# Two V rows of every prompt unit added by VectorE in a two-layer decoder step with expert retrieval

## The diff under test

Of each of the 15 prompt units before the last, slots 5 and 11 leave TensorE's sums (and ScalarE makes no diagonal matrix for them). VectorE adds them into `x`, one unit after their dot products, right behind the dot product of the same slot in the next unit. That is 30 more such rows a layer beside the 8 of the last unit, which stay. The gathers stay as they are, except that the one that reuses the buffer of such a row waits for VectorE.

```diff
-ADDED = [ROWS - TOPK + k for k in range(1, TOPK, 2)]
+ADDED = [n * TOPK + k for n in range(NUNITS) for k in range(TOPK)
+         if UNITS[n][0] < 2 and (k in (5, 11) if n < NUNITS - 1 else k % 2 == 1)]
 SUMMED = [i for i in range(ROWS) if i not in ADDED]
...
+                def add_rows(i):
+                    n, t = ADDED.index(i), UNITS[i // TOPK][0]
+                    if n or l:
+                        dve.wait_ge(v_added, l * len(ADDED) + n)
+                    dve.wait_ge(v_loaded[i % NV], (l * VUSES[i % NV] + i // NV + 1) * 16)
+                    stt(x[:, t, :], vbuf[i % NV], coefs[:, i:i + 1], x[:, t, :], ALU.mult, ALU.add)\
+                        .then_inc(v_added, 1)
...
                         dot(n, k)
                         if n and k == 1:
                             coef(n - 1)
+                            dve.wait_ge(coef_ready, l * NUNITS + n)
+                        if (n - 1) * TOPK + k in ADDED:
+                            add_rows((n - 1) * TOPK + k)
                         if n * TOPK + k == first_of_1:
                             residual_part(0, tile_summed)
...
                 dve.wait_ge(coef_ready, (l + 1) * NUNITS)
-                for n, i in enumerate(ADDED):
-                    if n:
-                        dve.wait_ge(v_added, l * len(ADDED) + n)
-                    dve.wait_ge(v_loaded[i % NV], (l * VUSES[i % NV] + i // NV + 1) * 16)
-                    stt(x[:, 1, :], vbuf[i % NV], coefs[:, i:i + 1], x[:, 1, :], ALU.mult, ALU.add)\
-                        .then_inc(v_added, 1)
+                for i in ADDED:
+                    if i // TOPK == NUNITS - 1:
+                        add_rows(i)
                 dve.wait_ge(v_added, (l + 1) * len(ADDED))
                 residual_part(1)
```

## What the kernel has to compute

```python
D_MODEL = 1024; SEQ = 256; DEPTH = 2; DEC_BATCH = 8; DEC_SEQ = 4
PEER_HEADS = 8; PEER_NKEYS = 128; PEER_TOPK = 16

def block(xb):
    q = (xb @ wq).reshape(PEER_TOK_BLK, PEER_HEADS, 2, PEER_HALF).astype(jnp.float32)
    sc = jnp.einsum('nhcd,hckd->nhck', q, keys_f)
    ...
    experts = jnp.take_along_axis(cidx, fp, axis=-1)
    gate = jax.nn.softmax(fv, axis=-1)
    ug = u[experts]
    vg = v[experts]
    act = jax.nn.gelu(jnp.einsum('nd,nhkd->nhk', xb, ug).astype(jnp.float32), approximate=False)
    return jnp.einsum('nhk,nhkd->nd', (gate * act).astype(xb.dtype), vg)
# the result is added to the residual x
```

## Baseline

| | |
|---|---|
| time, median of 3 runs | 2819.49 us (2813.59 to 2838.71) |
| profiled execution | 2823.25 us, span 2821.3 us |
| TensorE matmul busy | 2366.4 us, 84% of the span |
| VectorE busy | 1433.7 us, 51% |
| ScalarE busy | 584.7 us, 21% |
| GpSimd busy | 1348.6 us, 48% |
| data moved by DMA | 760.83 MB, mean 270 GB/s |
| mean granted TensorE clock | 0.905 of full speed |

### Profiler output for the unedited kernel

The page is one execution under the profiler, slowest core; times in us unless marked ns, Lnnn a source line. Parts: engine busy times, 40 slices in busy tenths (PEclk is TensorE's granted clock), DMA queues, the critical chain, the costliest instruction groups (busy, mean ns, idle before and its releaser), DMA issues.

```text
span 2821.3 us, 27729 instructions
## 1 busy us (share of the span) xinstructions
PE 2366.4 (84%) x9296; PEld 1306.6 (46%) x9296; DVE 1433.7 (51%) x3341; ACT 584.7 (21%) x1450; POOL 1348.6 (48%) x1202
## 2 busy tenths in 40 slices
PE   8978778897989898877799786879889899898775
PEld 5768547443434434521266783564344344355211
DVE  2146326775554655365502553367756456443655
ACT  1132211211222210121112322122122122111211
POOL 0000003887666885477500000058867577745774
PEclk9989689899999998899899895989999999987998
DMA  4300414999999999899822004179999999996997
GB/s 161 107 3 1 146 60 168 342 342 375 395 378 364 399 385 389 294 409 409 336 99 77 3 1 146 65 240 345 334 392 396 376 381 392 391 359 231 401 409 286
DMA packets 305173, 760.83 MB, mean 270 GB/s; under 512 B 43956, under 2 KB 130212, under 8 KB 304778
## 3 DMA queue, kind: packets, MB, share of 16 engines
q0 software_dynamic: 167984, 608.46, 56.6%
q1 hardware_dynamic: 137050, 150.61, 16.0%
HBM read 751.94 MB, written 6.24 MB: 269 GB/s over the span
## 4 chain that ended last, share of the span: by engine, by line
PE 56%; DMA 14%; POOL 11%; DVE 7%; issue 6%; SPq 3%; ACT 2%; POOLq 1%; DVEq 0%; ACTq 0%
PE psum L879 53%; POOL arena L808 6%; POOL arena L796 5%; DMA arena<-in_peer_u,arena 4%; DMA arena<-in_w_out 4%; PE psum L887 3%; DMA arena<-in_cache_fox_kv 2%; DVE arena L1674 2%; DMA arena<-in_peer_v,arena 1%; SPq L671 1%; SPq L756 1%; DVE side L1674 1%; DVE arena L2231 1%; SPq L667 1%; POOLq L639 1%
## 5 line engine op out<-in xcount | busy, mean ns | idle before, releaser
L879 PE MATMUL psum<-arena 128*128 128x512 f32 (+9 forms) x4336 | 1466.6, 484 | 233.1 <-ACT arena L1640 102.6
L879 PEld LDWEIGHTS psum<-arena 128*128 128x128 f32 (+7 forms) x4336 | 589.0, 167 | 1017.4 <-issue 792.6
L2231 DVE CUSTOM_DVE_ANT_0 arena<-arena,side 128x1024 f32<-128x1024 f32 x576 | 701.9, 1220 | 526.6 <-DMA arena<-in_peer_u,arena 526.0
L796 POOL DMA_INDIRECT arena<-in_peer_u,arena x576 | 672.4, 1167 | 410.0 <-DVE arena L1674 226.7
L808 POOL DMA_INDIRECT arena<-in_peer_v,arena x576 | 650.4, 1129 | 415.4 <-PE psum L879 285.1
L879 PE MATMUL psum<-hT,arena 128*128 128x288 f32 (+2 forms) x1664 | 349.6, 373 | 4.9 <-DMA arena<-in_peer_wq 2.9
L879 PEld LDWEIGHTS psum<-hT,arena 128*128 128x128 f32 x1664 | 299.8, 209 | 68.6 <-issue 16.4
L1388 ACT ACTIVATE arena<-psum 128x512 f32<-128x512 f32 (+7 forms) x236 | 118.4, 512 | 787.9 <-PE psum L879 461.1
L1640 ACT ACTIVATE arena<-keep,arena 128x128 f32<-128x128 f32 (+1 forms) x560 | 186.2, 383 | 369.5 <-PE psum L879 185.8
L879 PE MATMUL psum<-arena,hT 128*128 128x512 f32 (+8 forms) x640 | 208.1, 454 | 1.0 <-DVE hT L1674 1.0
L879 PE MATMUL psum<-side,arena 128*128 128x128 f32 (+3 forms) x848 | 125.7, 310 | 24.1 <-ACT side L1388 9.3
(11 more groups left out here) (171 smaller groups left out, 1209.2 us busy)
## 6 DMA issues: line engine op xcount, KB each, us to landing
arena<-in_cache_fox_kv SPq DMA_DIRECT2D x256, 128.0 KB
arena<-in_w_in SPq DMA_DIRECT2D x10, 2048.0 KB, 8.4
arena<-in_peer_wq SPq DMA_DIRECT2D x8, 2048.0 KB, 13.2
arena<-in_cache_dil_kv SPq DMA_DIRECT2D x32, 512.0 KB
arena<-in_peer_wq SPq DMA_DIRECT2D x16, 1024.0 KB
arena<-in_peer_u,arena POOLq DMA_INDIRECT x576, 8.3
arena<-in_peer_v,arena POOLq DMA_INDIRECT x576, 8.0
arena<-in_w_out SPq DMA_DIRECT2D x4, 2048.0 KB, 11.8
```

Of the source, the lines that this page charges most:

```text
L796: pool.indirect_dma_start(ubuf[i % NU], None, a["peer_u"].rearrange("l e d -> (l e) d"), expert_rows(l, n, k)).then_inc(u_loaded[i % NU], 16)
L879: return pe.matmul(out, lhsT, rhs, start=start, stop=stop)
L2231: v.tensor_tensor_reduce(ubuf[i % NU], ubuf[i % NU], hrow[:, t, :], 1.0, 0.0, ALU.mult, ALU.add, dots[:, i:i + 1]).then_inc(dot_done, 1)
```

## Timing with the edit

The edit cost 1.2% of the run time.

The changed kernel takes 2856.97 us (median of 10 runs, 2839.01 to 2872.44) against 2820.53 us before (10 runs): a ratio of 1.0121, 95% interval 1.0087 to 1.0155. It is 36 us slower. The profiled execution of the changed kernel is its fastest one, 2834.05 us (span 2832.1 us), 11 us above the one before (2823.25 us); so its trace shows less than the whole loss.

What follows compares the result with a forecast made beforehand. The prediction took full DMA and, elsewhere, TensorE as alternating limits; the bound, all 113 us gained, would need a faster DMA. It kept 11 us a layer, 22 us in all, giving 2797 us, range 2765 to 2824 us.

Steps and rivals of the forecast that it cites:

- The DMA is full in most of the retrieval, so TensorE's saving counts only where TensorE sets the pace: 11 us a layer.: Retrieval stages: DMA and TensorE alternate as limit; no DMA byte goes, so 11 us a layer stay, 22 in all.
- Its terms, 6, 4 and 4 to 6 us: Savings: 80 us from 560, 6; 80 us from 1100, 4; retrieval start and single waits in full stretches, 4 to 6.
- One row costs TensorE 1.88 us, so 113 us of its work go.: TensorE in the retrieval: 30 rows a layer leave at 1.88 us each, 56 us a layer and 113 us in all.
- The additions cost VectorE 38 us a layer, mostly inside its waits for U rows.: VectorE in the retrieval: 30 rows a layer at 1.28 us each, 38 us, mostly hidden in waits for U rows.
- The strongest way to a slower time: Dense stretches: VectorE's V-row stops delay TensorE and gathers; 2858 us without gain, about 2835 with some; slower by over 1%: 0.13.

## Review

### Why the prediction was wrong

It said 2797 us, faster by 22 us; the kernel takes 2857 us, slower by 36 us. Main cause: the additions that VectorE took over, not what TensorE lost. With the additions done and TensorE still summing every row the kernel was 0.89% slower than before (2847.48 us); with the rows left out of TensorE's sums and nobody adding them it could not be told from the kernel before (2825.31 us, 0.19% slower, interval from 0.26% faster to 0.64% slower). The two together make 1.08% of the 1.21% measured. So two steps failed: the additions, taken to hide in VectorE's idle time, cost some 25 us, and TensorE's relief, taken to bring 22 us, brought none.

The steps, one by one:

- **The DMA is full in most of the retrieval, so TensorE's saving counts only where TensorE sets the pace: 11 us a layer.** Right in direction, still too generous. (Its terms, 6, 4 and 4 to 6 us, make 14 to 16 us a layer; it took 11 without saying why.) With the rows simply left out, the whole gain was nothing (ratio 1.0019, interval 0.9974 to 1.0064). TensorE's share of the chain of work that ended last fell from 56% to 47%, GpSimd's rose from 11% to 17% and the DMA's from 14% to 16%: the prediction had GpSimd only as one that waits, and it was a next limit.
- **One row costs TensorE 1.88 us, so 113 us of its work go.** This term failed in size. TensorE's busy time fell by 66 us (2366.4 to 2299.9 us) with the change and by 51 us with the rows left out, since its granted clock fell: 0.903 before, 0.881 with the change, 0.886 with the rows left out. In the profiled execution with the rows left out the clock was 0.883 against 0.905 before; over 2820 us that is, by an estimate from these numbers, 124 us more at 1.2 GHz instead of 2.4 and so up to 62 us more busy time, just what is missing from the 113 us. The Trainium skill, "TensorE: Matmul & The Clock Gate", section "HAM oscillation", says that pauses of TensorE put its clock back to the half rate. By that rule holes cost clock, and the runs agree: all kernels with 26 or 30 rows a layer taken off TensorE have 0.881 to 0.888, all that keep them or drop only four have 0.8995 to 0.9045.
- **The additions cost VectorE 38 us a layer, mostly inside its waits for U rows.** This was the decisive error. VectorE's waits for U did shrink (526 to 474 us over the kernel, for 77 us of additions), so the time was there; what was missed is who depends on *when* VectorE works. GpSimd issues the gathers. One that starts while VectorE runs an instruction with two operands in SBUF ends 0.81 us after that instruction: it takes 0.94 us when nothing holds it, 1.6 to 1.9 us when it starts early under a dot product.

  At the end of each layer, in its last four units and without sample work, GpSimd has about 0.1 us to spare in a slot of 2.58 us. An addition there moves the dot products against the gathers, the collisions repeat slot after slot, and these units take 169.1 and 175.6 us (layer 0 and 1) instead of 164.3 and 165.0. With only the four additions a layer of these slots the kernel was 0.48% slower, 14 us. With the whole change, but with one-operand sums of the same length for the dot products of the last four units, it took 2835.18 instead of 2856.97 us, 20 to 22 us less; about 3 of these would come without the change too, as the traces without and with such sums in the kernel before have it (329.3 and 326.0 us for these units of both layers). So some 14 to 20 us of the 36 are this. The 26 other additions a layer, without these four, cost 0.90%, so the parts don't add up exactly at this noise.

  The Trainium skill, "SBUF — State Buffer", section "SBUF: two separate sides", names an exclusive lock: VectorE with two SBUF inputs and a GpSimd operation that reads SBUF shut each other out for a whole instruction. The trace agrees, with a gather that reads its row numbers from SBUF: 0.94 us under a one-operand sum and 1.63 us under the addition.
- **The strongest way to a slower time: VectorE stops in its order for a V row, and dots and sample pieces come later; half of the additions' time on the path, 2835 to 2858 us.** The time fits (2857 measured), its chance of 0.13 was far too low, and the fit is in part luck: the price was half of 77 us, a share that nothing had measured, and the collisions of gathers with dot products, some half of the loss, weren't in it. In the profiled execution VectorE did stop for V rows before the additions, 19 times and 19 us in all. With one-operand sums for all dot products, so that none could hold a gather, the change still cost 19 us (2825.35 against 2806.03 us), 15 of them by the traces in units 0 to 11, where the sample work is woven in.

  Whether that is VectorE's lateness, TensorE's clock (0.8845 against 0.900) or the additions' own hold on gathers (31.6 us more of gather time) isn't separated: with TensorE still summing every row, these units were 5 and 6 us a layer longer than before, with the rows left out and no additions 2 and 5 us. With a one-operand sum in place of each addition the kernel took 2845.93 us, 11 us less than with the addition and within the noise of it; so their own hold isn't the main part.

Open is also why the trace of the changed kernel shows only 11 us. In units 12 and 13, where TensorE is the limit, the ten profiled executions (two layers each, with and without the change) take from 117.0 to 134.3 us: 117 to 122 us where the clock is at 1.2 GHz for 34 to 48 us of them, 126 to 134 us where it is so for 51 to 75 us. The profiled kernel before has 122.4 and 130.6 us, the changed one 118.7 and 119.0 us, so 15 us of its loss are hidden in that execution. Whether the change makes the long form more frequent wasn't measured.

### What to carry to other kernels

When GpSimd issues gathers close to the DMA's pace, the time of a VectorE instruction isn't its only price: look how long gathers take that start under each kind of VectorE instruction, and how much GpSimd has to spare for each pair of gathers. Idle time of VectorE that is a wait for GpSimd's gathers isn't free for work that delays those gathers. And work taken off TensorE in single pieces, where something else sets the pace, may be paid back in its clock; to leave the rows out altogether is the cheap test of what a relief can bring.

### What the runs showed of the hardware that was not expected

- How long VectorE holds a gather is exact: of 436 gathers in the kernel before that start under a dot product with at least 0.15 us of it left, eight in ten end between 0.807 and 0.814 us after it; 499 that start while VectorE runs nothing take 0.933 to 0.940 us (nine in ten). A plain addition of two 128x512 operands in SBUF holds a gather in the same way (14 cases in the kernel before with one-operand sums for dot products, median 0.810 us after its end); a one-operand sum doesn't (386 cases there, median 0.937 us for a gather).
- Two-operand dot products cost this kernel 12 to 18 us even before the change: with a one-operand sum of the same length it took 2806.03 us, against 2817.92 us in the same session (ratio 0.9937, interval 0.9901 to 0.9974). GpSimd's mean gather went to 957 and 969 ns, from 1129 and 1167 ns:

```profile
L796 POOL DMA_INDIRECT arena<-in_peer_u,arena x576 | 558.4, 969 | 416.6 <-DVE arena L1674 228.0 <-issue 146.9 <-DVE arena L2231 41.7
L808 POOL DMA_INDIRECT arena<-in_peer_v,arena x576 | 551.4, 957 | 603.7 <-PE psum L879 490.3 <-issue 101.3 <-DVE arena L2231 12.1
```

- TensorE's clock can stay at 1.2 GHz while the trace shows the engine busy throughout. With the rows left out it did so from 1113.8 us on for 61.4 us (busy 60.8 us of them, clock 0.50), where the kernel before had a mean of 0.73 (first the kernel with the rows left out, then the kernel before):

```profile
1113.80:1175.20 61.40, 60.80 (x220) 49.18 (x218) 10.94 (x21) 4.38 (x14) 16.35 (x18) 0.50 0.74 253
```

```profile
1110.00:1175.00 65.00, 65.00 (x304) 45.13 (x303) 17.15 (x40) 11.08 (x31) 22.94 (x23) 0.73 0.83 278
```

The Trainium skill, "TensorE: Matmul & The Clock Gate", section "What's actually happening", has activity release the throttle; in this stretch it did not, and the measurement decides.
